# Narrow fp32 products in two 64-column strips of the array, with 66 tokens moved instead of 128

## The chip, the cores and the metric

One Trainium2 chip, all eight cores, one program; each core computes 64 of the 512 tokens. The metric is the device time of the slowest core in microseconds, the median of the runs shown. TensorE (PE in the rows; PEld is its weight load), VectorE (DVE), ScalarE (ACT), GpSimd (POOL) and SyncE (SP) run their own instruction streams and wait for each other by semaphores.

## The reference

One decoder layer on x of shape (1, 512, 1024), fp32:

```
h   = rmsnorm(x);  P = h @ W_in            # q, six K/V heads, 24 gates, u (512), two merge gates (1024 each)
yA  = gates * (compressed + selected-block + window attention)      # 8 heads of 64, 2 K/V heads -> 512
      (compressed keys and values: gelu(flat(32 tokens) @ w1) @ w2)
yB  = s5(u): 32 groups, 64 complex states each, gelu, y * sigmoid(y @ w_glu)   # -> 512
x   = x + (sigmoid(ga) * (yA @ W_pA) + sigmoid(gb) * (yB @ W_pB)) @ W_out
up  = causal_conv3(rmsnorm(x) @ W_up)      # 1024 -> 2 x 2816
x   = x + (silu(gate) * val) @ W_down      # 2816 -> 1024
out = rmsnorm(x)
```

The inputs are random; widths are 1024 (model), 512 (mixers) and 2816 (feed-forward).

## The kernel before, in words

Features lie on the 128 partitions and tokens along the free dimension. A core needs keys, values and the state input of all tokens before its own, so these products (`feature`, lines 702 to 704, and the V products) run over 512 tokens, with both operands split in a high and a low part and three cheap matmuls for each. Everything that concerns only its own tokens, 64 and two before them for the convolution (NQ = 66), is a *narrow product*: the weight block (128x128, fp32) is the stationary operand and the tokens move. TensorE handles an fp32 product as two instruction pairs (weight load and matmul), so one product gives two records in the trace.

All weights come as *units* of 512 KB in the order of the list `UNITS`: eight 128x128 blocks each, and one output block of 128 features for most. With their numbers: the first 40 are projections, compression weights (W1K, W1V), queries and gates, with GLU0 and GLU1 as 38 and 39; M0 to M7 (40 to 47, mixing, W_pA and W_pB), O0 to O7 (48 to 55, W_out), UP0g to UP21v (56 to 99, W_up), DN0 to DN21 (100 to 121, W_down). SP's queue loads them in that order (`load`, line 371) into 15 slots, used in turn once the ten wide units have been split; a load waits until TensorE is done with the unit that held its slot (`w_done`).

TensorE's order is written out by hand. `narrow` (line 730) does gates, queries, mixing and GLU; `compress` (line 750) the compression; line 835 the 24 attention gates; `halves` (line 1000) the O and UP units. The gates G8 to G15 are placed between the attention's steps. Then come, in order: four half units of M (`project(0, ...)`, input yT), GLU (input yg), four half units of M, all eight halves with the other branch (input yb), O0 to O7 (input mg), the UP units (input h2), and the down-projection (line 1029).

The UP units go in eleven steps `b` of four. After each, VectorE applies the norm, the three-tap convolution (seven operations) and, one step behind, the product with silu, which ScalarE makes. The down-projection works the other way round: the activations are stationary, the weights move with 512 columns, and both are split. ScalarE makes the high part `dh` of a DN unit, placed in its order behind silu of the steps 7 (DN0, 1), 8 (DN2 to 4), 9 (DN5 to 7) and 10 (the rest); GpSimd or VectorE (line 358, `down_rest`) subtracts it from the weights. GpSimd has DN0 to DN7, 10, 13, 16 and 19, VectorE the other ten, after its last convolution. A buffer of eight `dh` goes round. At the end the two token halves are folded (line 1039), and the last norm and the store follow.

The inputs of the narrow products have `TAIL` = 62 more columns than tokens at the end, set to zero, since each product moves 128 columns at a step of 66: the first 66 are this block's, the others belong to the next block, and what they give goes to columns of the bank that no one reads.

Of the kernel before, what the change touches and what calls it, by code (L numbers as in the profile page):

```python
# [17 lines left out]
F32 = mybir.dt.float32  # L18
# [69 lines left out]

TAIL = P - NQ

# [40 lines left out]
def build(nc, wst, xT, cst_d, mask_d, pre_d, late_d, pos_d, outT):  # L131
    with ExitStack() as ctx:
# [3 lines left out]
        def at(name, shape, dt, offset):  # L136
            return nc.alloc_sbuf_tensor_at(name, shape, dt, offset=BASE + offset)
# [18 lines left out]
        diag = at("diag", [QT, 2, QT], F32, H + 8 * K + 8704)  # L156
        yT = at("yT", [P, REP * NQ + TAIL], F32, H + 8 * K + 8704 + 768)
        H_END = H + 8 * K + 8704 + 768 + 1344
        WH = H + 32 * K
# [32 lines left out]
        vst = put("vst", [P, NQT, VN])  # L192
        xown, hn = put("xown", [P, KT, NQ]), put("hn", [P, KT * NQ + TAIL])
        qT = put("qT", [P, REP, NQ])
# [39 lines left out]
        at_[0] = TT  # L234
        yg, yb = put("yg", [P, NI * OT + TAIL]), put("yb", [P, NI * NQ + TAIL])
        mt, mg = put("mt", [P, 2, 4 * NQ]), put("mg", [P, KT * NQ + TAIL])
        assert at_[0] <= V1
        at_[0] = U
        x1, h2, sq2 = put("x1", [P, KT, NQ]), put("h2", [P, KT * NQ + TAIL]), put("sq2", [P, KT, NQ])
        assert at_[0] <= TT  # L240
# [457 lines left out]
        def _(pe):  # L698
# [27 lines left out]
            def narrow(name, out, x_, n=KT, first=0, step=NQ, at=0):  # L726

                w = unit(name)
                for k in range(n):
                    ins = M.matmul(out, w[:, first + k], x_[:, step * k + at:step * k + at + P],  # L730
                                   start=(k == 0), stop=(k == n - 1))
                return ins

            def quarter(i, n):
                return psum(i)[:, P * n:P * n + P]

# [5 lines left out]
            def compress(n, m):  # L742
                w = unit(f"W1{'KV'[n]}{m}")[:].rearrange("p a b -> p (a b)")
                if m == 0:
                    pe.wait_ge(fl_ok, n + 1)
                    if n:
                        pe.wait_ge(gel_ok, 2)
                for k in range(4):
                    for hc in range(2):
                        ins = M.matmul(psum(5 + hc)[:, 0:NKV * NCMP], w[:, 256 * k + P * hc:256 * k + P * hc + P],  # L750
                                       flat[:, n, 4 * m + k].rearrange("p a b -> p (a b)"),
                                       start=(m == 0 and k == 0), stop=(m == 3 and k == 3))
                ins.then_inc(w_done, 1)
# [80 lines left out]
            for k in range(KT):  # L834
                ins = M.matmul(psum(7)[0:NG, 64:64 + P], pr("ng")[:, NG * k:NG * k + NG], hn[:, NQ * k:NQ * k + P],
                               start=(k == 0), stop=(k == KT - 1))
# [156 lines left out]
            def halves(name, out, x_, second):  # L993


                w = unit(name)
                for k in range(KT):
                    if k == 3:
                        pe.wait_ge(*second)
                    ins = M.matmul(out, w[:, k], x_[:, NQ * k:NQ * k + P], start=(k == 0), stop=(k == KT - 1))  # L1000
                return ins
# [44 lines left out]
        def _(v):  # L1046
# [35 lines left out]
            for k in range(KT):  # L1082
# [3 lines left out]
                if k == 1:  # L1086
                    lo(0)
            own.step(V.memset(hn[:, KT * NQ:], 0.0))

# [359 lines left out]
            for s in range(4 * NT):  # L1449
# [11 lines left out]
                if 8 <= s < 11:  # L1461
                    states_back(s - 8)
            for a_, n in ((yT, QR), (yg, NI * OT), (yb, NI * NQ), (mg, KT * NQ), (h2, KT * NQ)):
                own.step(V.memset(a_[:, n:], 0.0))
            v.wait_ge(pv_mm, 4)
# [250 lines left out]
```

## Time and profile before

| | |
|---|---|
| median of 3 runs | 387.07 us (386.75, 387.07, 401.12) |
| profiled execution: time, span of its slowest core | 401.12 us, 398.9 us |
| spans of the cores in it | 383.1 to 398.9 us |
| busy in the slowest core | PE 348.5, PEld 298.7, DVE 254.3, ACT 100.8, POOL 135.0 us |
| moved by DMA, per core | 71.51 MB, mean 179 GB/s |
| PE records | 2321 matmuls, as many loads |

The profiled execution is one in which six of the eight cores had a lower granted TensorE clock; cores 2 and 3 had not, so the rows below are of core 2, where nothing else is said. A row of windows gives: stretch in us from the start of the span, its length, busy us and (in brackets) the number of instructions of PE, PEld, DVE, ACT and POOL, the granted clock (1.00 is 2.4 GHz), the share of time in which the DMA engines were busy, and GB/s. A row of groups gives line, engine, operation, output<-input, stationary size (rows*columns) and moved size, count, busy us, mean ns of one, idle time before. A row of the timeline gives start, us, engine, line, what it is and the count; idle time before it and who ended it stand in brackets.

### The profile page before, as it was taken

The page shows a single profiled execution, that of the slowest core. Times are in us where ns is not written, and L with a number is a line of the kernel's source. Part 1 is how long each engine was busy: PE and PEld are TensorE (multiplying, and loading weights), DVE is VectorE, ACT ScalarE, POOL GpSimd, SP SyncE. Part 2 cuts the span into 40 slices and gives each one's busy share as a digit, 9 for nine tenths or more (in the row PEclk, how much of TensorE's full clock was granted, in tenths as well). Part 3 has the DMA queues.
Part 4 walks back from the last instruction along what each step waited for, and adds up shares of the span by engine and source line. Part 5 has one row for each costly group of instructions (what it writes and reads, how often), then busy time and mean ns, then how long its engine had stood idle before and what let it go on. Part 6 is the DMA issues. An engine that isn't in the chain of part 4 may idle for free.

```text
span 398.9 us, 5818 instructions; the slowest of 8 cores (383.1 to 398.9 us)
## 1 busy us (share of the span) xinstructions
PE 348.5 (87%) x2321; PEld 298.7 (75%) x2321; DVE 254.3 (64%) x505; ACT 100.8 (25%) x170; POOL 135.0 (34%) x126
## 2 busy tenths in 40 slices
PE   0789999999849899979978999999999999985582
PEld 0468888989849757745645799999999999963361
DVE  0875988994999965792579111112653645799956
ACT  3861061125002363230312221000100002336701
POOL 0723110058888999440043000000000004665900
PEclk9979999999987767855885888888899999998987
DMA  8994454896749703300310125997779988898000
GB/s 208 345 307 138 159 212 173 143 264 199 237 116 297 273 2 105 105 2 0 105 53 2 54 58 161 308 328 246 231 260 285 317 290 306 275 305 276 0 0 27
DMA packets 23934, 71.51 MB, mean 179 GB/s; under 512 B 6411, under 2 KB 6795, under 8 KB 23779
## 3 DMA queue, kind: packets, MB, share of 16 engines
q1 hardware_dynamic: 18432, 66.33, 51.9%
q10 hardware_dynamic: 5475, 4.81, 4.9%
q8 instruction: 18, 0.29, 0.3%
q14 instruction: 9, 0.07, 0.1%
HBM read 69.82 MB, written 1.31 MB: 178 GB/s over the span
## 4 chain that ended last, share of the span: by engine, by line
PE 58%; DVE 19%; POOL 14%; DMA 3%; ACT 3%; issue 2%; ACTq 0%; DVEq 0%; POOLq 0%
PE bank L1000 23%; PE bank L730 11%; POOL otab L390 4%; POOL tmpp L390 4%; PE bank L702 4%; PE bank L703 3%; PE bank L704 3%; DVE wr L358 3%; PE bank L921 3%; PE bank L913 2%; PE bank L1029 2%; DVE hl L1084 2%; POOL wr L358 2%; DMA late<-in_late 2%; PE bank L750 2%
## 5 line engine op out<-in xcount | busy, mean ns | idle before, releaser
L1000 PE MATMUL bank<-h,w 128*128 128x128 f32 x704 | 82.8, 283 | 0.3 <-DVE h L1491 0.3
L1000 PEld LDWEIGHTS bank<-h,w 128*128 128x128 f32 x704 | 82.3, 199 | 0.5 <-DVE h L1491 0.5
L358 POOL TENSOR_TENSOR wr<-w,dh 128x1024 fp32r<-128x1024 f32 x12 | 32.8, 2760 | 133.0 <-ACT dh L681 133.0
L730 PEld LDWEIGHTS bank<-hn,w 128*128 128x128 f32 x320 | 42.7, 214 | 1.6 <-issue 0.7
L730 PE MATMUL bank<-hn,w 128*128 128x128 f32 x320 | 43.3, 298 | 0.0
L702 PE MATMUL bank<-hh,wh 128*128 128x512 f32 x64 | 28.6, 446 | 14.3 <-DVE wl L1077 12.3
L1029 PE MATMUL bank<-dh,ggs 128*128 128x512 f32 x44 | 20.2, 459 | 11.0 <-DVE wr L358 8.3
L702 PEld LDWEIGHTS bank<-hh,wh 128*128 128x128 f32 x64 | 13.3, 208 | 19.0 <-DVE wl L1077 12.3
L703 PE MATMUL bank<-hl,wh 128*128 128x512 f32 x64 | 27.1, 423 | 0.0
L704 PE MATMUL bank<-hh,wl 128*128 128x512 f32 x64 | 26.9, 420 | 0.0
L913 PE MATMUL bank<-diag,prob 88*128 88x88 f32 x96 | 17.4, 347 | 6.6 <-DVE diag L1430 6.6
L1513 DVE TENSOR_TENSOR raw<-bank,nt 128x264 f32<-128x264 f32 x11 | 4.8, 432 | 28.4 <-PE bank L1000 28.3
L913 PEld LDWEIGHTS bank<-diag,prob 88*128 88x128 f32 x96 | 16.4, 258 | 8.2 <-DVE diag L1430 8.1
L1029 PEld LDWEIGHTS bank<-dh,ggs 128*128 128x128 f32 x44 | 9.1, 208 | 16.8 <-DVE wr L358 10.2
L687 ACT ACTIVATE sl<-cv 128x128 f32<-128x128 f32 x11 | 3.4, 310 | 72.0 <-DVE cv L1527 72.0
L681 ACT ACTIVATE dh<-w 128x1024 fp32r<-128x1024 f32 x22 | 21.3, 1042 | 0.4 <-PE bank L1029 0.4
L358 DVE TENSOR_TENSOR wr<-w,dh 128x1024 fp32r<-128x1024 f32 x10 | 20.1, 2077 | 0.1
L1029 PE MATMUL bank<-wr,ggs 128*128 128x512 f32 x44 | 18.9, 429 | 0.0
L905 PE MATMUL bank<-krot,qT 64*88 64x512 f32 x24 | 18.3, 852 | 0.0
L1000 PE MATMUL bank<-mg,w 128*128 128x128 f32 x128 | 17.5, 309 | 0.7 <-DVE mg L1483 0.7
L1000 PEld LDWEIGHTS bank<-mg,w 128*128 128x128 f32 x128 | 17.2, 223 | 0.9 <-DVE mg L1483 0.9
L1084 DVE SCALAR_TENSOR_TENSOR hl<-x,late,hh 128x512 fp32r<-128x512 f32 x8 | 11.3, 1452 | 10.1 <-ACT hh L500 10.1
(273 smaller groups left out, 656.2 us busy)
## 6 DMA issues: line engine op xcount, KB each, us to landing
w<-in_wst SPq DMA_DIRECT2D x122, 512.0 KB, 5.7
x<-in_xT SPq DMA_DIRECT2D x4, 512.0 KB, 10.2
pre<-in_pre ACTq DMA_DIRECT2D x1, 1546.0 KB, 13.9
u_scr<-uraw ACTq DMA_DIRECT2D x4, 256.0 KB, 2.4
uin<-u_scr ACTq DMA_DIRECT2D x8, 110.0 KB, 7.8
mask<-in_mask ACTq DMA_DIRECT2D x1, 528.0 KB
cst<-in_cst ACTq DMA_DIRECT2D x1, 359.5 KB, 7.8
rt<-in_pos ACTq DMA_DIRECT2D x1, 256.0 KB, 17.3
```

The lines of the kernel that those rows point to most:

```text
L358: N.tensor_tensor(rests[s][:], slots[s][:].rearrange("p a b -> p (a b)"), dh[:, k % DRING].bitcast(F32), ALU.subtract).then_inc(ready, 1)
L390: own.step(N.tensor_tensor(o, x, y, op))
L681: A.activation(dh[:, k % DRING], slots[s][:].rearrange("p a b -> p (a b)"), ACT.Copy).then_inc(d_hi, 1)
L702: M.matmul(out, s_hi, m_hi, start=first, stop=False)
L703: M.matmul(out, s_hi, m_lo, start=False, stop=False)
L704: return M.matmul(out, s_lo, m_hi, start=False, stop=last)
L730: ins = M.matmul(out, w[:, first + k], x_[:, step * k + at:step * k + at + P], start=(k == 0), stop=(k == n - 1))
L905: M.matmul(psum(s % 3)[0:QT], q2[rows, QT * i:QT * i + QT], krot[rows, b], start=True, stop=False)
L913: ins = M.matmul(psum(5 + s % 2)[:, QT * kt:QT * kt + QT], prob[:, s % PROBS, P * kt:P * kt + P], diag[:, s % 2], start=True, stop=True)
L1000: ins = M.matmul(out, w[:, k], x_[:, NQ * k:NQ * k + P], start=(k == 0), stop=(k == KT - 1))
L1029: ins = M.matmul(psum(5 + h), ggs[:, k].rearrange("p a b -> p (a b)"), w[:, cols], start=(k == 0 and part == 0), stop=(k == UPC - 1 and pa ...
L1084: V.scalar_tensor_tensor(out=hl[:, k], in0=x32[:, k], scalar=lt("gmix")[:, k:k + 1], in1=hh[:, k].bitcast(F32), op0=ALU.mult, op1=ALU.subt ...
```

## The change

Each product of a 128x128 block with the tokens becomes two, one for each 64 columns of the block, with outputs on partitions 0 to 63 and 64 to 127 of the same bank columns. This holds for `narrow`, `compress` and `halves`. The 24-column gate product (line 835) stays one. All of them move 66 tokens (72-token tiles from an offset of 6 for GLU; the compression moves 62 as before) and no longer 128; the padding columns and the six memsets that zeroed them go, and so does `TAIL`. The buffers behind them move by up to 256 bytes; the number of slots stays 15. `feature`, the V products, the attention and the down-projection stay.

```
+COLS = [slice(64 * i, 64 * i + 64) for i in range(2)]
...
                 for k in range(n):
-                    ins = M.matmul(out, w[:, first + k], x_[:, step * k + at:step * k + at + P],
-                                   start=(k == 0), stop=(k == n - 1))
+                    for cols in COLS:
+                        ins = M.matmul(out[cols], w[:, first + k, cols], x_[:, step * k + at:step * k + at + NQ],
+                                       start=(k == 0), stop=(k == n - 1))
...
             def quarter(i, n):
-                return psum(i)[:, P * n:P * n + P]
+                return psum(i)[:, P * n:P * n + NQ]
...
                     for hc in range(2):
-                        ins = M.matmul(psum(5 + hc)[:, 0:NKV * NCMP], w[:, 256 * k + P * hc:256 * k + P * hc + P],
-                                       flat[:, n, 4 * m + k].rearrange("p a b -> p (a b)"),
-                                       start=(m == 0 and k == 0), stop=(m == 3 and k == 3))
+                        for cols in COLS:
+                            at_ = 256 * k + P * hc + cols.start
+                            ins = M.matmul(psum(5 + hc)[cols, 0:NKV * NCMP], w[:, at_:at_ + 64],
+                                           flat[:, n, 4 * m + k].rearrange("p a b -> p (a b)"),
+                                           start=(m == 0 and k == 0), stop=(m == 3 and k == 3))
...
-                ins = M.matmul(psum(7)[0:NG, 64:64 + P], pr("ng")[:, NG * k:NG * k + NG], hn[:, NQ * k:NQ * k + P],
+                ins = M.matmul(psum(7)[0:NG, 64:64 + NQ], pr("ng")[:, NG * k:NG * k + NG], hn[:, NQ * k:NQ * k + NQ],
                                start=(k == 0), stop=(k == KT - 1))
...
                     if k == 3:
                         pe.wait_ge(*second)
-                    ins = M.matmul(out, w[:, k], x_[:, NQ * k:NQ * k + P], start=(k == 0), stop=(k == KT - 1))
+                    for cols in COLS:
+                        ins = M.matmul(out[cols], w[:, k, cols], x_[:, NQ * k:NQ * k + NQ],
+                                       start=(k == 0), stop=(k == KT - 1))
...
-            own.step(V.memset(hn[:, KT * NQ:], 0.0))
...
-            for a_, n in ((yT, QR), (yg, NI * OT), (yb, NI * NQ), (mg, KT * NQ), (h2, KT * NQ)):
-                own.step(V.memset(a_[:, n:], 0.0))
```

## Rows read from the trace of the kernel before

**Rows 1.** Cores: span and mean granted TensorE clock.

```profile
core 2: 383.1 us, clock 0.910
core 3: 384.2 us, clock 0.915
```

**Rows 2.** The chain that ended last, core 2: start us, us, what.

```profile
88.40 1.80 PE bank L730 x16
90.22 3.37 DMA w<-in_wst
...
156.70 2.04 POOL zc L417
...
182.13 1.79 PE bank L730 x16
...
213.65 2.60 PE bank L730 x16
...
221.73 18.15 PE bank L730 x160
```

**Rows 3.** Windows of core 2: M and GLU, O, UP, down-projection.

```profile
221.70:239.90 18.20, 18.17 (x162) 18.17 (x163) 2.50 (x8) 3.96 (x6) 0.00 (x0) 1.00 0.44 136
241.40:255.30 13.90, 13.90 (x124) 13.90 (x125) 1.21 (x3) 0.00 (x0) 0.00 (x0) 1.00 1.00 324
256.30:334.70 78.40, 78.38 (x701) 78.38 (x702) 43.80 (x102) 9.06 (x16) 12.03 (x5) 1.00 0.92 302
334.70:372.40 37.70, 28.45 (x89) 19.85 (x87) 32.35 (x28) 17.32 (x20) 20.77 (x7) 0.77 0.39 130
```

**Rows 4.** Groups of instructions, core 2, TensorE.

```profile
L750 PE MATMUL bank<-flat,w 128*128 128x62 f32 x128 | 14.5, 274 | 0.0
...
L791 PE MATMUL bank<-uin,ttab 128*64 128x55 f32 x128 | 4.2, 223 | 0.0
...
L835 PE MATMUL bank<-hn,pre 128*24 128x128 f32 x16 | 1.9, 273 | 0.0
...
L970 PE MATMUL bank<-xo,pre 128*32 128x72 f32 x64 | 1.3, 229 | 0.0
```

**Rows 5.** Core 5: a timeline row of TensorE and the window around it.

```profile
143.85 3.67 PE L791 MATMUL bank<-uin,ttab 128*64 128x55 f32 x64
...
143.90:147.50 3.60, 3.60 (x66) 3.50 (x65) 3.36 (x9) 0.00 (x0) 3.37 (x4) 0.50 0.02 5
```

**Rows 6.** Windows of core 2: DMA with and without a backlog, and a clock.

```profile
128.90:131.00 2.10, 2.10 (x67) 2.03 (x68) 2.03 (x3) 0.39 (x1) 1.94 (x3) 1.00 0.98 345
...
243.50:263.50 20.00, 19.61 (x176) 19.42 (x175) 3.76 (x8) 0.00 (x0) 0.00 (x0) 1.00 1.00 332
263.50:327.00 63.50, 63.50 (x572) 63.50 (x571) 35.29 (x93) 7.90 (x15) 5.32 (x3) 1.00 0.91 300
...
344.80:354.50 9.70, 7.50 (x18) 5.20 (x18) 9.44 (x12) 8.85 (x11) 5.62 (x2) 0.50 0.49 170
...
351.50:356.00 4.50, 3.94 (x11) 2.60 (x9) 4.50 (x2) 4.50 (x6) 4.50 (x3) 0.63 0.00 0
```

**Rows 7.** Waits of SP's queue, core 2: us in total, times, longest.

```profile
SPq L371 <- PE bank L1000: 77.0, 52, 2.6
```

**Rows 8.** DMA queues, core 2: packets, MB, share of 16 engines.

```profile
q8 instruction: 18, 0.29, 0.4%
```

**Rows 9.** Timeline of core 2, VectorE and ScalarE.

```profile
221.24 0.43 DVE L1466 COPY yT<-bank 128x264 f32<-128x264 f32 x1 [7.61 <-PE bank L921]
...
222.50 0.44 ACT L665 ACTIVATE yg<-yg 128x288 f32<-128x288 f32 x1 [2.70 <-DVE yg L1471]
...
299.94 0.42 DVE L1051 TENSOR_TENSOR cv<-raw,late 128x256 f32<-128x256 f32 x1
...
331.52 2.46 DVE L1051 TENSOR_TENSOR cv<-cv,cvt 128x256 f32<-128x256 f32 x1
...
347.36 20.23 DVE L358 TENSOR_TENSOR wr<-w,dh 128x1024 fp32r<-128x1024 f32 x10
```

More of the change, by code:

```diff
@@ L87 @@
 M_BANKS = [(1, 2), (6, 5)]
-TAIL = P - NQ
+COLS = [slice(64 * i, 64 * i + 64) for i in range(2)]
 CST = {}
@@ L156, in build @@
         diag = at("diag", [QT, 2, QT], F32, H + 8 * K + 8704)
-        yT = at("yT", [P, REP * NQ + TAIL], F32, H + 8 * K + 8704 + 768)
-        H_END = H + 8 * K + 8704 + 768 + 1344
+        yT = at("yT", [P, REP * NQ], F32, H + 8 * K + 8704 + 768)
+        H_END = H + 8 * K + 8704 + 768 + 1088
         WH = H + 32 * K
@@ L192, in build @@
         vst = put("vst", [P, NQT, VN])
-        xown, hn = put("xown", [P, KT, NQ]), put("hn", [P, KT * NQ + TAIL])
+        xown, hn = put("xown", [P, KT, NQ]), put("hn", [P, KT * NQ])
         qT = put("qT", [P, REP, NQ])
@@ L234, in build @@
         at_[0] = TT
-        yg, yb = put("yg", [P, NI * OT + TAIL]), put("yb", [P, NI * NQ + TAIL])
-        mt, mg = put("mt", [P, 2, 4 * NQ]), put("mg", [P, KT * NQ + TAIL])
+        yg, yb = put("yg", [P, NI * OT]), put("yb", [P, NI * NQ])
+        mt, mg = put("mt", [P, 2, 4 * NQ]), put("mg", [P, KT * NQ])
         assert at_[0] <= V1
         at_[0] = U
-        x1, h2, sq2 = put("x1", [P, KT, NQ]), put("h2", [P, KT * NQ + TAIL]), put("sq2", [P, KT, NQ])
+        x1, h2, sq2 = put("x1", [P, KT, NQ]), put("h2", [P, KT * NQ]), put("sq2", [P, KT, NQ])
         assert at_[0] <= TT
```

## The prediction

> **What bounds the kernel now.** I read the cores first [rows 1]. The profiled execution is the slowest of the three: span 398.9 us and 401.12 us as a time, so 2.2 us lie around the span. Two of its cores ran with a higher granted clock and spans of 383.1 and 384.2 us; 384.2 + 2.2 = 386.4 is within 0.7 us of the other two times (386.75 and 387.07). So I work on core 2 and carry its difference to the median of 387.07.
>
> Next the chain that ended last [rows 2]. It is held by VectorE steps and then by the GpSimd tables up to 158 us, by a mixture of VectorE and attention matmuls up to 221 us, by the narrow products almost without a break from 221.7 to 334.7 us (lines 730 and 1000), and then come the splitting of the down-projection's weights and a tail of 10.7 us (383.1 less 372.4) [rows 3]. The reader should see that the 113 us in the middle are pure TensorE issue; what the narrow products cost elsewhere is mostly hidden.
>
> **What one narrow product costs.** Each fp32 product is two matmul records, each with a weight load. At the granted clock 1.00 (2.4 GHz) 701 records take 78.38 us, 0.112 us each [rows 3]. Is that the load or the 128 moved tokens? The compression moves only 62 columns through the same 128x128 weights, in two bursts of 64 records: (14.5 - 2 x 0.27)/126 = 0.111 us. The gate product has a 24-column load and 128 moved tokens: (1.9 - 0.27)/15 = 0.109 [rows 4]. Either side alone is a full bound. So unpadding by itself would give nothing where a block is loaded whole, and halving the load without unpadding would give nothing either.
>
> The change does both and puts the two halves side by side. The trace has almost this form: line 791 loads 64 columns, writes in turn to partitions 0 to 63 and 64 to 127, and moves 55 columns, in two bursts of 64 records: (4.2 - 2 x 0.22)/126 = 0.030 us. Line 970, with four strips of 32 columns and 72 moved, needs (1.3 - 0.23)/63 = 0.017 [rows 4]. A product goes from 2 x 0.112 = 0.224 to 4 x 0.030 = 0.120 us, and a unit of eight products from 1.79 to 0.96 us. Bounds: 0.028 (half of a half-width load, 0.111/4) and 0.034 (half of 66/128 of 0.112, which is 0.029, and a sixth more, since line 791 doesn't sum over eight blocks in one bank). A change between whole-width and strip products costs between nothing and one drain (0.22 us); some ten lie on the path, so up to 2 us, in the range only.
>
> A rule of the Trainium skill speaks against this change: "TensorE: Matmul & The Clock Gate", section "Part 3: Packing small matmuls", says that weight loads overlap with matmuls in flight only when their row group differs, and these strips share all rows. Line 791's strips share all rows too, and its 0.030 us is about half of a half-width load, so by that row the trace does not agree. What it would do here is in the first rival.
>
> **Part by part, on core 2.**
> *Up to the mixing products (221.7 us).* In the chain stand gates 6 and 7 (G7 frees the slot of V1's load, whose 3.37 us of transfer follow), gates 12 and 13, and gate 15 with 2.60 us, partly at the half clock [rows 2], where one of each pair is shown. The first four save 0.83 us each, the last 1.2: 4.5 us. The other gates, the compressions and the queries lie beside VectorE and GpSimd chains: nothing. Bounds: 1 us (VectorE is the next to be late each time) and 8 us (some of the others had been late too). Of the six memsets that go, five stand in a wait of VectorE of 7.61 us [rows 9], hn's is one small step: nothing, at most 0.2 us. The mixing products start at 217.2.
> *M and GLU units.* 160 records, 18.15 us [rows 2], become 320 x 0.030 = 9.6, with group starts 9.9. The activation of yg ended at 222.94, 1.3 us after yT [rows 9], inside the 1.9 us that the first four half units still take, and yb (a sigmoid and a VectorE step, under 1 us) lies in the next 1.9: both stay covered. If not, about 1 us. End 227.1.
> *O units.* 13.9 us [rows 3] become 7.7; the 1.5 us between 239.9 and 241.4, in which mt and mg are made, stay. End about 236.3, and the first UP units follow.
> *UP units.* Forty-four units at 1.79 us now. At 0.96 us TensorE would be faster than the weights come. A unit is 0.524 MB. While the queue had a backlog (243.5 to 263.5 us) the DMA share was 1.00 at 332 GB/s, 1.58 us a unit; in the UP units today it is 0.91 at 300 GB/s, which is TensorE's own pace, and SP's queue waits 77 us in all for line 1000 to free slots [rows 6, 7]. So today's transfer has 9% to give and TensorE's gain of 46% stops there. There are 15 slots: unit 40 (M0) done releases unit 55. With the two GLU units done at 220 and 221 and M0 at 223.7, the queue never empties again, and unit n lands at about 221.7 + 1.58 (n - 52). TensorE, 9 us behind at first, has caught up with the transfers after some 16 units and from then takes each as it lands. The last UP unit (99) lands at 296.0, its products end at 297.1, against 334.7 now. Bounds of a unit's transfer: 1.52 us (345 GB/s, 128.9 to 131 us [rows 6]) and 1.65 (318 GB/s, midway to today's 302 in the UP units [rows 3], if all eight cores slow each other).
> *Down-projection.* Its matmuls aren't changed. Now it ends 37.7 us after the UP units [rows 3]: VectorE needs until 347.4 for the last convolutions, because its operations take 2.46 instead of 0.42 us while GpSimd subtracts, then ten subtractions of 20.2 us; ScalarE's and GpSimd's lie beside it [rows 9]. All weights had landed by 351.5 us [rows 6]. After the change DN21 lands at 221.7 + 109 = 330.7 us, so landings and splitting run together. ScalarE is in order: behind silu of step 7 it waits for DN0 (lands 297.5), behind that of step 8 for DN4, behind step 9 for DN7 (308.6); silu of step 10 comes at 310 and VectorE's subtractions start at 312. Ten at 2.02 give 332.4, the last not before 330.7 + 1.0 + 2.0 = 333.7; TensorE's backlog of some 3.5 us (now 4.8, from the last subtraction at 367.6 to 372.4) ends it at 337.2, so 40 us after the UP units. Tail as now, 10.8 us: 348.0.
> Sum: 383.1 - 348.0 = 35.1 us, of which 4.5 come before the mixing products, 33.1 from these to the last UP unit, and 2.5 are given back. 387.07 - 35.1 gives **352 us**.
>
> **The rivals.**
> *The strips take turns (slower).* If the two halves don't overlap, a record costs 0.056 to 0.060 (half of line 750's load or 66 of 128 tokens [rows 4], and a little for the start), a product 0.24 against 0.224. From the mixing products to the last UP unit are 496 products: + 8 us, with those in the chain before about + 9, and the down part as now: 396 us. It turns slower as soon as a record costs over 0.056. Against it stands line 791, with the same shape of load; for it, only that line 791 sums nothing over blocks. Chance 0.03. If not even a strip's load and its own product overlap, a record costs 0.056 + 0.058, a product 0.456, and 496 products add 115 us: 502 us, chance under 0.01, since no record of this trace behaves so. The quoted rule, taken strictly, would give this second time.
> *TensorE stays the bound at the half clock.* The granted clock was 0.50 (1.2 GHz) in 344.8 to 354.5 us, where TensorE worked and waited in turn [rows 6]; with strips the UP units would be some 65% busy. At the half clock line 791 needs 3.67/64 = 0.057 us a record, drain included [rows 5], a unit 1.8. If that held throughout, the UP units would go at today's 1.79 and M and O too: only single microseconds are left, 370 to 385. But at that pace TensorE has no pauses, and the stretches without pauses here have 1.00 [rows 3]; so at most it changes to and fro, and the 15 slots level that out. Chance of it mattering by over 15 us: 0.10, time about 376.
> *Instructions arrive too slowly, or all DMA suffers.* Instructions come in 18 fetches, 0.29 MB [rows 8]; 2321 records with as many loads make about one fetch for 129 records, 14.4 us apart now and 3.9 us at 0.030. If each cost 1.3 us in the open (0.4% of 16 engines over 383 us, by 18), M and O would lose about 6 us and UP units still keep to 1.58: 358. With transfers at 1.65 us as well: 365. Line 791 shows no gap in 64 records. Chance 0.17.
> *More than the forecast.* Transfers at 1.52, and 8 us before the mixing products: 352 - 4 - 4 = 344. Chance 0.09.
> *The forecast* as worked out, 347 to 358: 0.60.
>
> **How the numbers follow.** The likeliest case gives 352. The range of 342 to 367 leaves out the first two rivals and a little at the lower end. A measurement of this kernel can tell about 2% from no change, so faster means under 379.3 and slower over 394.8. The half-clock rival falls half there, half here: faster 0.91, within 2% 0.06, slower 0.03.
>
> **What would show it.** Right: records of line 1000 as strips start 0.03 us apart in pairs; from about 222 us DMA share 1.0 and some 330 GB/s without a break for 109 us; the waits of SP's queue on line 1000 gone; TensorE waiting for w<-in_wst in the second half of the UP units; the UP units ended near 297 us on a core like core 2; the down part about 40 us with ScalarE waiting for DN units. Wrong: a pace of 0.056 or more; DMA share well under 1 in the UP units with TensorE busy; a granted clock of 0.5 over most of them; an end of the down part that doesn't follow the landings.

## The result and the profile after

The ratio of the changed kernel to the one before is 0.9678 (95%: 0.9645 to 0.971), faster by 3.2% or 12.5 us. Ratios here and below compare runs, on one chip, in which no die had a lower granted clock than the other (for the change 374.55 and 374.96 us; 384.16 is the median of all five), and where a ratio has no interval there were too few of them. 352 us were forecast, with 342 to 367 as the range: the sign is right, the size is a third of it.

The profiled execution of the change took 374.55 us, its slowest core 372.8 us. Core 2 again, beside core 5, whose timeline is the easier to read.

The cores after, against [rows 1] (no core stands out any more):

```profile
core 2: 369.4 us, clock 0.837
...
core 5: 372.6 us, clock 0.862
core 6: 372.8 us, clock 0.870
```

The chain that ended last, core 2, against [rows 2] (start us, us, what):

```profile
82.74 1.09 PE bank L731 x32
...
213.57 0.94 PE bank L731 x25
...
220.11 9.59 PE bank L731 x320
229.81 2.21 issue
232.01 3.97 PE bank L1004 x113
235.98 3.60 issue
239.58 5.56 PE bank L1004 x127
```

The mixing and GLU products went as worked out: 18.15 us became 9.59, 0.030 us for each of 320 records. From 229.8 us on the chain has a new kind of row, "issue", between pieces of some 128 records: TensorE stands although nothing that the profile knows holds it.

Windows of core 2 against [rows 3]: M and GLU, O, UP, down-projection.

```profile
220.10:229.50 9.40, 9.39 (x320) 9.39 (x322) 2.48 (x8) 3.96 (x6) 0.00 (x0) 1.00 0.42 145
229.50:244.10 14.60, 8.79 (x238) 8.52 (x234) 2.50 (x6) 0.00 (x0) 0.00 (x0) 0.88 1.00 323
244.90:320.30 75.40, 54.94 (x1417) 53.52 (x1411) 44.74 (x103) 9.29 (x16) 10.56 (x5) 0.81 1.00 328
320.30:358.30 38.00, 28.90 (x91) 20.77 (x89) 34.69 (x29) 17.00 (x20) 22.63 (x8) 0.70 0.44 143
```

The DMA share of 1.00 at 328 GB/s is there, as forecast. But TensorE isn't waiting for weights. The stretches, from the start of one part's first product to the start of the next part's first, on core 2 (us):

| | before | after | difference | forecast |
|---|---|---|---|---|
| start of M | 221.7 | 220.1 | -1.6 | -4.5 |
| M, GLU | 18.0 | 9.4 | -8.6 | -8.3 |
| O | 15.4 | 15.4 | 0 | -6.2 |
| UP | 79.4 | 75.4 | -4.0 | -18.6 |
| down-projection, first to last product | 37.4 | 38.0 | +0.6 | +2.5 |
| tail | 11.2 | 11.1 | -0.1 | 0 |

The timeline of TensorE on core 5 shows what stops it (in brackets the idle time before the row and what ended it):

```profile
254.24 6.33 PE L1004 MATMUL bank<-h,w 128*64 128x66 f32 x128 [3.56 <-issue]
261.26 3.97 PE L1004 MATMUL bank<-h,w 128*64 128x66 f32 x128 [0.69 <-issue]
267.73 3.97 PE L1004 MATMUL bank<-h,w 128*64 128x66 f32 x128 [2.50 <-issue]
```

128 records, then a pause. (At the half clock a block can last as long as the wait for the next, and then the pause is gone: on core 2 there are two rows of 256 records.) 128 records with their 128 loads are 256 instructions, and queue q8, which brings instructions, carries 16 KB a packet. Over the whole span of core 2 it now brings 29 packets instead of 18 [rows 8], in its UP units (11 blocks of 128 records) 11 instead of 5. The whole span after, the UP units before, the UP units after:

```profile
q8 instruction: 29, 0.48, 0.5%
```

```profile
q8 instruction: 5, 0.08, 0.5%
```

```profile
q1 hardware_dynamic: 6741, 24.55, 98.6%
q8 instruction: 11, 0.18, 1.0%
```

75.4 us over 11 blocks are 6.9 us a block; the 128 records themselves last 3.97. The packets and the pauses belong together one by one: on core 2 packets of q8 start at 229.5, 236.8, 243.7, 251.8, 258.9 and 265.6 us, and the records behind the pauses at 232.0, 239.6, 246.3, 254.2, 261.2 and 268.8 us, 2.3 to 3.1 us after them. Core 2 is the quickest of the eight in the UP units, 75.6 us to the end of the last product; the slowest, core 6, takes 79.2, hardly less than the 79.4 of before. All the pauses of core 5 in O and UP, and the waits of its SP queue (us in total, times, longest), against [rows 7]:

```profile
PE bank L1004 <- issue: 32.1, 14, 3.6
...
SPq L371 <- PE bank L1004: 71.3, 52, 5.6
```

SP still waits 71 us for TensorE to free slots (77 before): the weights are early, the units had landed 10 to 18 us ahead of use. The clock fell too, in the stretches with pauses: 0.76 to 0.83 in the UP units of core 2, where it had been 1.00 without pauses.

```profile
260.00:280.00 20.00, 14.35 (x384) 14.06 (x383) 11.30 (x32) 0.93 (x3) 0.00 (x0) 0.83 0.98 308
280.00:300.00 20.00, 14.99 (x378) 14.66 (x380) 10.51 (x29) 0.93 (x3) 0.00 (x0) 0.79 1.00 325
300.00:320.30 20.30, 15.63 (x397) 15.17 (x393) 15.58 (x25) 5.57 (x7) 10.56 (x5) 0.76 1.00 337
```

### The profile page after: what moved, and what is told of

It reads as the page before. It is cut to its first block, busy times and chain, and to the rows that moved or that the text cites. A ratio compares the mean times of both kernels' runs of the same rounds, so it can differ in the third digit from the quotient of the medians.

```text
span 372.8 us, 8690 instructions; the slowest of 8 cores (368.9 to 372.8 us)
## 1 busy us (share of the span) xinstructions
PE 271.7 (73%) x3761; PEld 217.8 (58%) x3761; DVE 254.2 (68%) x499; ACT 101.1 (27%) x170; POOL 135.0 (36%) x126
## 4 chain that ended last, share of the span: by engine, by line
PE 35%; DVE 29%; POOL 15%; issue 11%; DMA 6%; ACT 3%; DVEq 0%; ACTq 0%; SPq 0%; POOLq 0%
PE bank L1004 15%; DMA w<-in_wst 6%; POOL otab L390 4%; PE bank L731 4%; POOL tmpp L390 4%; DVE wr L358 4%; PE bank L916 3%; PE bank L924 3%; PE bank L1034 3%; DVE sm L1065 2%; DVE hl L1089 2%; POOL wr L358 2%; PE bank L908 2%; POOL otab L417 2%; DVE wl L1082 2%
## 5 line engine op out<-in xcount | busy, mean ns | idle before, releaser
L1004 PE MATMUL bank<-h,w 128*64 128x66 f32 x1408 | 51.4, 241 | 27.4 <-issue 27.4
L1004 PEld LDWEIGHTS bank<-h,w 128*64 128x64 f32 x1408 | 50.0, 156 | 28.8 <-issue 28.7
L1034 PE MATMUL bank<-dh,ggs 128*128 128x512 f32 x44 | 21.7, 494 | 11.5 <-DVE wr L358 7.6
L704 PE MATMUL bank<-hh,wl 128*128 128x512 f32 x64 | 27.2, 425 | 0.0
L731 PEld LDWEIGHTS bank<-hn,w 128*64 128x64 f32 x640 | 22.7, 150 | 4.2 <-issue 4.0
L731 PE MATMUL bank<-hn,w 128*64 128x66 f32 x640 | 24.9, 237 | 0.0
L681 ACT ACTIVATE dh<-w 128x1024 fp32r<-128x1024 f32 x22 | 21.4, 1043 | 1.6 <-DMA w<-in_wst 1.2
L916 PEld LDWEIGHTS bank<-diag,prob 88*128 88x128 f32 x96 | 15.0, 237 | 11.3 <-DVE diag L1434 11.0
L1034 PE MATMUL bank<-wr,ggs 128*128 128x512 f32 x44 | 20.1, 458 | 0.0
L1082 DVE TENSOR_TENSOR wl<-w,wh 128x1024 fp32r<-128x1024 f32 x10 | 13.2, 1321 | 8.5 <-ACT wh L493 8.4
L493 ACT ACTIVATE wh<-w 128x1024 fp32r<-128x1024 f32 x10 | 10.5, 1054 | 22.6 <-DMA w<-in_wst 22.6
L407 POOL TENSOR_TENSOR uraw<-uraw,rs 128x512 f32<-128x512 f32 x4 | 7.5, 1879 | 23.8 <-DVE rs L1116 12.2
## 6 DMA issues: line engine op xcount, KB each, us to landing
x<-in_xT SPq DMA_DIRECT2D x4, 512.0 KB, 11.2
```

The lines of the kernel that those rows point to most:

```text
L681: A.activation(dh[:, k % DRING], slots[s][:].rearrange("p a b -> p (a b)"), ACT.Copy).then_inc(d_hi, 1)
L704: return M.matmul(out, s_lo, m_hi, start=False, stop=last)
L731: ins = M.matmul(out[cols], w[:, first + k, cols], x_[:, step * k + at:step * k + at + NQ], start=(k == 0), stop=(k == n - 1))
L916: ins = M.matmul(psum(5 + s % 2)[:, QT * kt:QT * kt + QT], prob[:, s % PROBS, P * kt:P * kt + P], diag[:, s % 2], start=True, stop=True)
L1004: ins = M.matmul(out[cols], w[:, k, cols], x_[:, NQ * k:NQ * k + NQ], start=(k == 0), stop=(k == KT - 1))
L1034: ins = M.matmul(psum(5 + h), ggs[:, k].rearrange("p a b -> p (a b)"), w[:, cols], start=(k == 0 and part == 0), stop=(k == UPC - 1 and pa ...
```

## The experiments

The theory after the result: TensorE's instructions come in blocks of 128 records, and a block takes about 7 us while the weight transfers fill the DMA engines, longer than strips need (3.9 us) and less than whole products do (14.3 us). Rivals: pauses made by the strips themselves, by late weights, or by the clock. The clock speaks against itself already in the change: over the eight cores its mean in the UP units goes from 0.81 to 0.96, and the core at 0.81 takes 75.6 us, the one at 0.96 takes 77.1.

**Half the weights (half_load).** Each UP unit loads 256 of its 512 KB, and half of its products use whatever stands in the slot; only the time is of use.

```
+ if INDEX["UP0g"] <= n <= INDEX["UP21v"]:
+     sp.dma_start(slots[s][:, 0:KT // 2],
+                  wst[n][:, 0:KT * P // 2].rearrange("p (a b) -> p a b", b=P)).then_inc(w_in[s], 16)
+     return
```

> The UP units load only half of their bytes (256 KB instead of 512 KB, so their products are with partly stale weights; the time alone is looked at). Theory A (TensorE's pauses in the O and UP units are waits for its own instructions, whose fetch stands behind a backlog of weight transfers): in the UP units the DMA share falls under 0.7 and the pauses, 27.7 us in all now, shrink to under 5 us; the 44 UP units take about 45 to 50 us instead of 70 us. Theory B (a fetch takes as long whatever else the DMA does, or the pauses have another source): the UP units still take 65 to 70 us with a pause of 2 to 3.5 us every 128 records. Theory C (the weights themselves are late): as A.

Measured: 365.13 us, one run (387.53 to 390.25 before). UP units of core 3: 57.9 us, 5.3 us a block; pauses for the supply in O and UP together 12.7 us, where core 3 of the change has 27.2:

```profile
242.50:300.40 57.90, 46.26 (x1416) 44.50 (x1413) 43.84 (x101) 9.18 (x16) 9.77 (x5) 0.97 0.86 247
```

```profile
PE bank L1007 <- issue: 12.7, 10, 3.4
```

With the DMA share at 0.86 the pauses more than halve: the traffic matters. But the share didn't fall under 0.7 nor the UP units to 50 us, as theory A had it, and it was left open whether the supply is slower than TensorE by itself; eighth_load answers that.

**Fewer loads in the queue (q3, q5).**

```
+ if n >= 54:
+     ps, pu = place[n - 3][:2]      # q5: n - 5
+     sp.wait_ge(w_in[ps], 16 * pu)
```

> The changed kernel, with SP's queue holding back: from unit 54 on a load is only issued when the load three units before has landed, so never more than three weight transfers are outstanding (now the median load lands 8.3 us after its issue, which is about five). Theory A (fetches stand behind the backlog): a fetch has at most 4.8 us of weights ahead of it instead of 8, the pauses in the UP units fall from 27.7 us to under 12 us, the UP units end 10 to 15 us earlier and the kernel takes 358 to 366 us. Theory B (fetch time doesn't depend on the backlog): pauses stay and the time stays within 1% of the changed kernel's 374.6, or gets worse if three outstanding loads don't fill the DMA engines.

> The change, but SP starts a weight load from unit 54 on only when the fifth load before it has landed, so at most five loads of 0.5 MB stand in the DMA queues instead of up to 15. Theory (a block of instructions waits behind the weights that are already queued): with fewer queued the blocks come every 5 to 6 us instead of 6.7 in the UP units, and pauses fall from 22-31 us to 10-20; weights land no later than 338 us, if five loads are enough to keep the DMA engines at 330 GB/s; the UP units take 66 to 74 us, ratio 0.955 to 0.965. Rival (the block shares the bandwidth with whatever is being moved, however long the queue): cycle 6.7 us and ratio 0.968 as in the change; with only three outstanding (run q3) the engines ran dry and nothing was gained.

Measured: q3 380.65 us median, ratio 0.976 (0.9679 to 0.9841), so nothing gained on the change and theory A's 358 to 366 missed; q5 384.23 us median, lowest 376.2 (388.94 before). With three outstanding loads the first blocks of the UP units came sooner, every 5.9 to 6.2 us at a DMA share of 0.91 (core 2), but then the DMA engines ran dry (share 0.87 over the UP units) and TensorE waited for weights as well, the last of which landed at 355 to 359 us instead of 338. With five the share is 1.00 and everything is as in the change, the block at 7.0 us and the pauses at 31.4 us (core 5):

```profile
242.60:319.90 77.30, 49.27 (x1419) 47.67 (x1415) 45.00 (x103) 9.29 (x16) 10.64 (x5) 0.93 1.00 324
```

```profile
PE bank L1007 <- issue: 31.4, 14, 3.9
```

The reason given for the run, that the block waits behind what is queued, falls: 5 or 15 loads in the queue give the same. What counts is how busy the engines are. The price of relief is bandwidth that the weights need.

**Whole products, 66 tokens moved (unpad), and strips in turn with these (mix).**

```
-COLS = [slice(64 * i, 64 * i + 64) for i in range(2)]
+COLS = [slice(0, P)]                                              # unpad
-                    for cols in COLS:
+                    for cols in ([slice(0, P)] if name[-1] == "v" else COLS):   # mix
```

> Only the unpadding: 66 tokens moved, blocks whole (no strips), no memsets. If the weight load alone is a full bound of 0.112 us a record, as the compression rows say, the time is that of the kernel before within 0.5%, 387 us, and the UP units take 78 us as before. If the moved tokens were the bound, records would come every 0.058 us and the kernel would gain 30 us.

> The changed kernel, but the UPv units (every second UP unit) as whole 128-column blocks with 66 tokens moved. Instructions per pair of UP units fall from 128 to 96. Theory A or B (instruction supply is the bound in the UP units): a fetch of 256 instructions now lasts 0.96 + 1.79 us for 48 record pairs, 7.3 us a fetch, which is over the 6.4 us that a fetch cycle takes now, so the pauses nearly go, and the UP units take 1.38 to 1.45 us each, 61 to 64 us in all instead of 70; the kernel takes 366 to 369 us. If TensorE's own work were the bound, it would be slower by 22 x 0.83 = 18 us. If weights were the bound (1.58 us a unit), no change.

Measured: unpad 471.78 us median (463.46 to 473.18), ratio 1.2149 (1.2085 to 1.2213); mix 411.5 (409.62 to 416.91). 387 and 366 to 369 were expected. One execution of unpad has both levels of the clock at the same time; core 1, then core 0:

```profile
280.00:300.00 20.00, 20.00 (x181) 20.00 (x181) 11.10 (x30) 1.00 (x4) 0.00 (x0) 1.00 0.89 287
```

```profile
280.00:300.00 20.00, 20.00 (x96) 20.00 (x95) 6.96 (x18) 1.85 (x3) 0.00 (x0) 0.50 0.51 146
```

At 1.00, 181 records in 20 us are 0.111 us each with 66 tokens moved as with 128: the load alone is the full bound, and unpadding by itself brings nothing, as the prediction said. At 0.50 it is 0.208. Six of the eight cores (458 to 470 us) fell to 1.2 GHz in the O units and stayed there to the end of the UP units, with TensorE busy all the time; the two others took 393.9 and 393.4 us. In each of unpad's six runs four to seven cores took 457 us or more; no core of the kernel before took over 415 in any run. What differs from it is that the matmuls move 66 columns and not 128 (and that the memsets of the padding are gone, before these stages). In mix some cores fell too, for long stretches (core 4), while core 3 kept 1.00:

```profile
280.00:300.00 20.00, 20.00 (x174) 19.14 (x175) 5.25 (x16) 0.62 (x2) 0.00 (x0) 0.50 0.62 196
```

So the padding that seemed waste held the clock up on most cores; mixpad_o below, which differs from mix in the padding and in four O units, has 1.00 over the UP units on six cores and 0.81 on two, and 0.50 on none. The experiments after this leave the padding on wherever a block is loaded whole.

**Parts of the change alone (whole_ou: strips all but O and UP; back: strips only from M on).**

```
+                    whole = True          # whole_ou, in halves(); moves 128 with zeroed padding
+                    whole = x_ is hn      # back, in narrow(); compress() whole too
+                    for cols in ([slice(0, P)] if whole else COLS):
```

> The changed kernel, but O and UP units as before: whole 128-column blocks and 128 tokens moved (their inputs padded again). Strips stay in the gates, queries, compression, M and GLU. The M and GLU stage gained 8.5 us in the changed kernel; O gained nothing there (13.8 us against 13.9) and the UP units 1 to 8 us. Theory A (instruction supply took the gain of O and UP): the granted clock stays at 1.00 in O and UP, no pauses, UP units 78 us, and the kernel takes 377 to 380 us, so the strips in O and UP are worth only 3 to 6 us of the 104 ns by 416 products (43 us) that they save on paper.

> The changed kernel, but strips only from M on (M, GLU, O, UP); gates, queries and compression whole with 128 tokens as before. The chain before the mixing products gained only about 1 us of the 4.5 forecast: behind the shorter compression TensorE waits 8 us for VectorE, and the granted clock falls to 0.5 for the next wide product. Theory (front strips are worth nothing, hidden or given back by the clock): the mixing products start within 1.5 us of the changed kernel's 220.6 us and the time is within 0.5% of 374.6 us. Rival (gates 12, 13 and 15 gave their 2.8 us): 376.5 to 378 us.

Measured: whole_ou 390.38 us median, lowest 379.53 (388.1 before), so about 0.978 by that one run; back 381.05 us, ratio 0.9799 (0.9764 to 0.9835). whole_ou, core 2, UP units at whole width with the DMA share at 0.97 and no pauses:

```profile
245.00:324.30 79.30, 78.91 (x707) 78.72 (x706) 44.43 (x103) 9.06 (x16) 12.03 (x5) 1.00 0.97 316
```

The strips in O and UP, over 80% of the narrow products from M on, bring about 1% (0.978 against 0.968; on core 2 the spans are 371.5 and 369.4 us); M, GLU and what lies before them bring 2.2%. In back M starts at 224.1 to 227.0 us on its cores, in the change at 218.6 to 221.5: 4.5 us between the medians, and 1.2% between the ratios. The front is worth what the prediction had worked out; the expectation for back, that it was worth nothing, was wrong. That core 2 starts M at 221.7 before, only 1.6 us later than in the change, has another reason, which stands between 74 and 83 us: before, the change and back, core 2:

```profile
74.00:83.00 9.00, 9.00 (x54) 7.18 (x54) 7.80 (x37) 3.35 (x6) 1.79 (x5) 1.00 1.13 229
```

```profile
74.00:83.00 9.00, 8.54 (x34) 6.66 (x36) 7.80 (x38) 1.28 (x2) 1.21 (x4) 0.67 0.65 227
```

```profile
74.00:83.00 9.00, 6.88 (x21) 5.51 (x22) 7.87 (x37) 2.56 (x4) 0.00 (x0) 0.64 1.15 200
```

Gate 6 starts at 79.51 in the first and at 82.74 in the second, since the wide products before it ran in part at half the clock. From gate 6 to M it is 142.2 us before and 137.4 after: -4.8 us. Back has the low clock here without any strips in front, so the strips need not be its cause; it stays open.

**Fewer records, no pause (mixpad_o, mix13, mix14): every second, third, fourth O and UP unit whole and padded.** A whole unit is 16 records and 1.79 us, one in strips 32 and 0.96: the whole ones give the supply time to catch up, and their padding keeps the clock.

```
+                    whole = INDEX[name] % 3 == 0    # mix13;  % 4 in mix14;  UPv and O1, 3, 5, 7 in mixpad_o
+                    for cols in ([slice(0, P)] if whole else COLS):
+                        n_ = P if whole else NQ
```

> The changed kernel, but every second O and UP unit whole and padded to 128 moved tokens, the others in strips. A pair of units takes 0.96 + 1.79 = 2.75 us of TensorE and 48 records. Theory A (one fetch of 256 instructions, 128 records, at a time, 6.6 us from one to the next while the weight queue is full): 128 records now last 7.3 us, longer than a fetch, so no pauses; UP units 1.38 us each, 61 us in all; TensorE uses up the 15 us by which weights lie ready; the clock stays at 1.00. Kernel 360 to 365 us. Theory B (the weights' transfer at 1.58 us a unit is the bound in the UP units): 70 us for the UP units and 374 us as in the changed kernel. TensorE's own work as the bound would make it slower, 385 us.

> As the run with every second unit whole, but every third. Three units take 2 x 0.96 + 1.79 = 3.71 us and 80 records; 128 records last 5.9 us of TensorE, under the 6.6 us of a fetch, so by theory A a pause of 0.7 us remains with each fetch: 1.38 us a unit again, 61 us for the UP units, 360 to 366 us, the same within 1% as every second. By theory B 374 us.

> As mix13, but every fourth O and UP unit whole and padded instead of every third. Per four units 3 x 64 + 32 = 224 instructions of each kind pair instead of 3 x 32 x ... : a unit in strips is 32 records, a whole one 16, so the mean is 28 records a unit against 26.7 in mix13, 24 in mixpad_o and 32 in the change. Theory (the UP units take the longer of two times, TensorE's own and the supply of instructions at about 7 us per 128 records): TensorE's own is (3 x 0.96 + 1.79 + 0.32)/4 x 44 = 55 us, the supply 44 x 28 / 128 x 7 = 67 us, so 65 to 69 us and pauses of 8 to 12 us, ratio 0.952 to 0.958. Rival (what counts is only TensorE's time, drains included): 57 to 60 us, ratio below 0.945.

Measured: mixpad_o 0.953 (0.95 to 0.956; lowest 370.48 us), mix13 0.951 (0.9474 to 0.9547; lowest 367.73), mix14 0.9686 (0.9647 to 0.9725; lowest 375.74). The UP units of core 2 in this order:

```profile
244.70:312.90 68.20, 67.64 (x1058) 63.49 (x1058) 42.11 (x103) 8.46 (x15) 4.66 (x2) 1.00 0.99 326
```

```profile
240.00:302.40 62.40, 60.26 (x1178) 56.99 (x1174) 39.37 (x105) 5.30 (x12) 0.32 (x1) 1.00 1.00 332
```

```profile
240.10:309.70 69.60, 58.50 (x1237) 55.09 (x1234) 41.99 (x105) 7.96 (x15) 3.57 (x2) 0.98 1.00 329
```

mix13 and mixpad_o, whose intervals overlap, are the fastest versions, 1.7 and 1.5% ahead of the change; both were expected a few us faster still, and mix14, expected at 0.952 to 0.958, brings nothing on the change. The supply explains the right side: 44 units of 26.7, 28 and 32 records are 9.2, 9.6 and 11 blocks; at 6.9 us each this is 63, 66 and 76 us, against 62.6 to 67.0, 66.4 to 71.9 and 75.6 to 79.2 measured over the eight cores (mix13, mix14, the change; core 2, shown above, is the shortest in mix13 and in the change). In mix13 the two bounds nearly meet: TensorE is busy for 60.3 of the 62.4 us. In mixpad_o (24 records, 57 us by this) TensorE alone is the bound, with no pause for the supply. There 22 units of each kind should take 60.5 us and TensorE is busy for 67.6: 0.16 us for each of 43 changes between whole and strips. The records show it directly: from a whole product to a strip the starts lie 0.205 us apart instead of 0.112. By the Trainium skill, "TensorEngine Tiling (Array Packing)", section "Key Properties", a change of tiling mode drains TensorE. The trace agrees, with these 0.16 us, less than the 0.22 of one drain that the prediction had as its upper bound. mix14 lost more than its stage shows, as six of its cores reached M only at 226.8 to 229.2 us.

**Silu before the copies (mix_late).** Of mix13, with all the `dh` of ScalarE behind the last silu.

```
-                for k in {7: [0, 1], 8: [2, 3, 4], 9: [5, 6, 7]}.get(b, []):
-                    down_hi(k)
-            for k in range(DRING, UPC):
+            for k in range(UPC):
                 down_hi(k)
```

> The strips with every third O and UP unit whole and padded, as in mix13, and besides, ScalarE copies the first eight down-projection weights to their rounded form only after it has applied silu to the last UP pair, not between steps 7 and 10. Theory (ScalarE, being in order, holds silu of steps 8 to 10 back behind the landing of DN0 to DN7, and the last PSUM banks of the UP products with it): the UP part ends 1 to 3 us earlier than in mix13, but the eight copies now come after it; the down part ends at most 5 us earlier (about 343 instead of 348 on core 2), ratio 0.94 to 0.95. Rival (the weights' landing at 333 us and the splitting behind it set the end): no change, ratio 0.951 as mix13, or worse by the eight copies that lay beside other work: eight of 0.9 us, ratio 0.965.

Measured: 379.51 us median, lowest 372.86 (388.94 before: 0.959). On core 3 the UP units end at 305.0 and the down part at 349.5, 44.5 us; in mix13, core 2, 302.4 and 347.8, 45.4 us. Nothing gained that counts, and the rival holds: the chain of core 3 runs, after the UP units, through the splitting of the weights (start us, us, what).

```profile
309.78 19.31 POOL wr L358 x7
...
332.40 13.45 DVE wr L358 x4
```

**More instructions for whole products (extra12).**

```
+ if name[:2] == "UP":
+     for _ in range(12):
+         pe.wait_ge(hn_ok, 1)        # before each of 352 products; long true
```

> Leaves nothing of the computation out: the kernel before (whole blocks, padded), in which each product of the UP units has twelve more wait instructions on TensorE, all of them satisfied long before. A product is then 16 instructions instead of 4, and the 44 UP units 5632 instead of 1408. Theory (TensorE's instruction supply): the queue that brought 18 blocks of instructions before brings about 17 more (4224 / 256), one per two units, and the UP units are paced by it: 22 blocks at 5 to 6.7 us, 110 to 147 us instead of 79, with TensorE standing in front of the first record after each block for over 1 us. Rival (the pauses of the change come from the strips, as drains or changes of mode, and the number of instructions doesn't matter): blocks of two units follow each other without a pause, the UP units lengthen at most by what a satisfied wait costs by itself, which shows evenly between the records of every product and not once every 16 products; at nothing a wait they stay at 79 us.

Measured: 548.81 us, and nothing decided about the supply. q8 has 26 packets (18 before), 8 more instead of 17, so the twelve waits are about six instructions (8 x 256 / 352 = 5.8). The time went to the waits themselves, 0.45 us a product without any longer pause, and a block every 17 us asks little of the supply. What it adds is on the clock: whole and padded products, but with gaps between them, ran at 0.51 on all eight cores (core 2):

```profile
269.80:507.10 237.30, 235.21 (x707) 174.49 (x706) 40.14 (x108) 12.21 (x20) 18.56 (x8) 0.51 0.30 100
```

**An eighth of the weights (eighth_load).** As half_load, with 64 KB a unit: seven of a unit's eight blocks are not loaded, and their products use whatever stands in the slot.

```
+ if INDEX["UP0g"] <= n <= INDEX["UP21v"]:
+     sp.dma_start(slots[s][:, 0:1], wst[n][:, 0:P].rearrange("p (a b) -> p a b", b=P)).then_inc(w_in[s], 16)
+     return
```

> The change, but each of the 44 UP units loads only the first of its eight 128x128 blocks (64 KB instead of 512 KB); the products of the other seven use whatever stands in the slot. TensorE's instructions are the same as in the change. Theory (instructions are supplied one block at a time, and a block takes longer while the DMA engines are full: 6.8 us per 128 records at a DMA share of 1.0, about 5.3 at a share near 0.8): with the share under 0.2 in the first half of the UP units a block takes 4.0 to 5.0 us there, the 44 units 48 to 56 us, pauses 4 to 12 us. Rival A (the supply has a pace of its own, about 5 us per 128 records with nothing else moving, and the traffic adds the rest): blocks stay at 4.8 to 5.5 us, 53 to 60 us for the units, pauses of about 1 us remain at every block. Rival B (the traffic has nothing to do with it and the shorter time with half the loads had another reason): as with half the loads, 58 to 64 us.

Measured: 355.94 us median (388.08 before). The UP units take 50.0 to 56.3 us over the eight cores, 4.5 us a block on core 6. Its timeline has 639 records, five blocks, in one piece, and the windows show the share beside it:

```profile
242.08 18.95 PE L1007 MATMUL bank<-h,w 128*64 128x66 f32 x639
261.29 0.90 PE L1007 MATMUL bank<-h,w 128*64 128x66 f32 x20 [0.26 <-issue]
```

```profile
250.00:260.00 10.00, 10.00 (x350) 10.00 (x347) 9.31 (x26) 0.93 (x3) 0.00 (x0) 1.00 0.33 76
260.00:270.00 10.00, 9.70 (x314) 9.33 (x312) 9.31 (x26) 0.62 (x2) 0.00 (x0) 1.00 0.32 87
270.00:280.00 10.00, 7.67 (x248) 7.44 (x246) 9.52 (x19) 2.51 (x4) 4.13 (x2) 0.99 1.01 367
```

While the share is near 0.3 strips run on core 6 at 0.030 us with hardly a break, the whole clock with them, and a block takes 3.8 us, which is TensorE's own time for it. On core 2, at shares of 0.25 to 0.30, a small seam is left at most blocks, and a block takes 4.1 to 4.3 us:

```profile
248.59 7.97 PE L1007 MATMUL bank<-h,w 128*64 128x66 f32 x256 [0.31 <-issue]
256.87 3.97 PE L1007 MATMUL bank<-h,w 128*64 128x66 f32 x128 [0.32 <-issue]
```

From 270 us, when the DN units come and the share is 1.0, the pauses are back, among the same UP units with the same instructions. The other cores have their long pauses (over 1 us, up to 4.5) in the UP units at the same place, behind the rise of the share. That excludes a pace of the supply of its own near 5 us (rival A) and the strips as a cause: it is the traffic.

## Why the prediction was wrong, point by point

*What a strip costs* was right: 0.030 us by the row of line 791 and 0.030 measured, in M and GLU, the gates, and every block of the UP units at 1.00. The strips run side by side: in M the records start 0.007 and 0.052 us apart in turn, while 66 moved columns alone, with a load of only 24 columns in the gate product of the change, cost 0.059 us a record ((1.1 - 0.22)/15):

```profile
L838 PE MATMUL bank<-hn,pre 128*24 128x66 f32 x16 | 1.1, 222 | 0.0
```

The rule weighed in the prediction ("TensorE: Matmul & The Clock Gate", "Part 3: Packing small matmuls" in the Trainium skill), that weight loads overlap with matmuls in flight only when their row group differs, doesn't hold for them. That the load alone is a full bound was right too (unpad).

*Up to the mixing products*: 4.5 us forecast, 4.8 from gate 6 on, 4.5 against back; 3.2 us were lost again ahead of gate 6 at the low clock. *M and GLU*: 8.3 forecast, 8.6 measured.

*O and UP* is the step that failed, in the words "at 0.96 us TensorE would be faster than the weights come" and "from then takes each as it lands". TensorE doesn't get 0.96 us a unit while the weights stream: its instructions come at 6.9 us for four units, 1.72 us a unit. That is slower than the transfers (1.58), so it never catches up with them. It is the mechanism of the third rival (0.17) with the size missed. I had priced a block at 1.3 us of open time, from the mean time of a q8 packet, and let the transfers hide it in the UP units. A packet does take only 0.9 to 2.0 us in the change (0.9 to 1.6 before). What costs is the time between packets, and the trace of before could not show it: with a block needed only every 14.3 us it was always in time. The 64 records of line 791 are half a block, too short to see a seam. O took 15.4 us as before instead of 9.2, UP 75.4 instead of about 61: together 20.8 of the 21.4 us that are missing on this core.

*Down part*: 2.5 us given back were forecast, 0.6 on core 2 and up to 4 on others (41.3 us on core 5 against 37.4). Its start follows the UP units' end, not the landings; the last weights landed at 338.4 us. VectorE's ten subtractions start 15.1 us after the last UP product (12.7 before), because four of its last operations, and not three, fall beside GpSimd's subtractions and take 2.5 instead of 0.4 us, against [rows 9]. One of them, and the subtractions:

```profile
327.76 2.46 DVE L1056 TENSOR_TENSOR cv<-cv,cvt 128x256 f32<-128x256 f32 x1
...
335.38 20.20 DVE L358 TENSOR_TENSOR wr<-w,dh 128x1024 fp32r<-128x1024 f32 x10
```

*Of the rivals* the clock was there as well (0.81 to 0.96 over the UP units, by core), but as a follower of the pauses. It adds little to them: core 5, with the clock at 0.93, is no faster in the UP units (76.4 us) than core 2 at 0.81 (75.4). The reason given against this rival, that stretches without pauses have the full clock, held for the kernel before and not in general: unpad had no pauses and 0.50.

*What stays open*: by what way full DMA engines delay an instruction block (the packet itself is short), and what lowers the clock between 74 and 83 us.

## What to carry to other kernels

Before TensorE's work is cut into more, shorter instructions, count them per microsecond of the stage: here 256 instructions come in one block, every 6.9 us while the DMA engines are full, and every 3.8 to 4.3 us when they are a third busy. Such a stage has two floors, bytes and instructions, and a mix of long and short forms that meets both beat the pure change (ratio 0.951 against 0.968). Before padding is removed from a stage that some other side bounds, look at the granted clock of a trial: it may be what the padding pays for.

## What the runs showed of the hardware that I had not expected

- A block of 16 KB of TensorE's instructions (128 records with their loads) took 6.9 us with the DMA share at 1.00, 5.3 at 0.86, and 3.8 to 4.3 at 0.3; 5 or 15 queued loads of 512 KB made no difference.
- Whole 128x128 blocks with 66 columns moved, TensorE never idle: granted clock 0.50 on six of eight cores for some 175 us, 0.208 us a record. The same blocks with 128 columns moved: 1.00 and 0.112.
- A change between whole blocks and 64-column strips cost 0.16 us (mixpad_o).
- Two fp32 strips of 64 columns over all 128 rows ran side by side, 0.030 us a record of 66 columns, with sums over eight blocks in the bank as well.
